# Contracting only the filled rows in the forgetting attention: 16 rows in place of 128 for the meta block, 40 in place of 128 for the decay bias

## What was changed

The products at L2706 contract over the tokens of their key block alone: 16 rows for the first, 128 for the others. `sel8` and `chl` have 40 partitions in place of 128, so that the bias matmul at L2680 contracts over 40 rows. The memset of the first block of `fpt` goes, as the rows it made zero are read no more; the memsets of `sel8` and `chl` write 40 partitions.

```diff
-CUM_HI, CUM_LO, CUM_ROWS = slice(0, 8), slice(32, 40), P
+CUM_HI, CUM_LO, CUM_ROWS = slice(0, 8), slice(32, 40), 40
...
     g.memset(k.fvz[:, :, :, :, :], 0.0)
-    g.memset(k.fpt[:, :, 0, :], 0.0)
...
             for c in range(b + 1):
-                last = mm(k.acc[:, 0, lo:hi], k.fvz[:, i % 2, c, h, :], k.fpt[:, h, c, 0:n],
+                clo, chi = BLOCKS[c]
+                last = mm(k.acc[:, 0, lo:hi], k.fvz[0:chi - clo, i % 2, c, h, :], k.fpt[0:chi - clo, h, c, 0:n],
                           start=(h == 0 and c == 0), stop=(h == 1 and c == b))
```

## The computation

```python
def fox_attention(q, k, v, log_f, key_valid):
    cum = jnp.cumsum(log_f, axis=-1)
    ...
        s = jnp.einsum('bhqd,bhkd->bhqk', q[:, :, start:end], k[:, :, :end]).astype(jnp.float32) * scale
        s = s + cum[:, :, start:end, None] - cum[:, :, None, :end]
        ...
        p = jax.nn.softmax(jnp.where(allowed, s, -jnp.inf), axis=-1)
        outs.append(jnp.einsum('bhqk,bhkd->bhqd', p.astype(v.dtype), v[:, :, :end]))
```

## The kernel as it stood

| | before |
|---|---|
| time, median of 3 runs | 2067.6 us (2066.09 to 2074.26) |
| profiled execution, its own time | 2067.6 us |
| its span | 2065.7 us |
| mean granted TensorE clock | 0.958 |
| TensorE matmul busy | 1930.2 us, 93% |
| TensorE weight load busy | 1872.9 us, 91% |
| VectorE, ScalarE, GpSimd busy | 1408.2, 912.8, 100.4 us |
| share of the chain that ended last | TensorE 74%, VectorE 12% |
| attention stretch of layer one, 1004.00 to 1068.90 us | TensorE busy 63.55 of 64.90 us |

### One profiled run, no edit

The page is one execution under the profiler, slowest core; times in us unless marked ns, Lnnn a source line. Parts: engine busy times, 40 slices in busy tenths (PEclk is TensorE's granted clock), DMA queues, the critical chain, the costliest instruction groups (busy, mean ns, idle before and its releaser), DMA issues.

```text
span 2065.7 us, 36763 instructions
## 1 busy us (share of the span) xinstructions
PE 1930.2 (93%) x14822; PEld 1872.9 (91%) x14822; DVE 1408.2 (68%) x2231; ACT 912.8 (44%) x1371; POOL 100.4 (5%) x164
## 2 busy tenths in 40 slices
PE   7997899998799999999999999999999999889997
PEld 7896789988799989998999999998999889889997
DVE  6996576777666577755766677747775576677764
ACT  3443443443455354433555444435443355444442
POOL 0201021100000000002100000000000210000000
PEclk7998898989899999999999999999999999999999
DMA  8783110005355545543232535543554333353552
GB/s 350 263 308 131 42 42 1 1 1 166 116 189 189 181 140 172 193 153 123 103 109 99 173 135 181 186 166 137 171 193 156 123 103 123 100 194 136 186 201 101
DMA packets 43447, 301.40 MB, mean 146 GB/s; under 512 B 4736, under 2 KB 6928, under 8 KB 11072
## 3 DMA queue, kind: packets, MB, share of 16 engines
q1 hardware_dynamic: 42736, 296.90, 41.2%
q0 software_dynamic: 592, 2.87, 0.4%
HBM read 298.70 MB, written 1.05 MB: 145 GB/s over the span
## 4 chain that ended last, share of the span: by engine, by line
PE 74%; DVE 12%; DVEq 5%; ACT 3%; issue 3%; DMA 1%; POOL 0%; ACTq 0%; POOLq 0%; SPq 0%
PE acc L698 20%; PE acc L700 19%; PE acc L699 19%; DVE w_lo L669 3%; ACT w_hi L662 2%; DVEq L845 1%; PE mb L721 1%; PE acc L2033 1%; DVEq L1423 1%; PE mb L2033 1%; PE acc L2706 1%; DVE upd L794 1%; DMA land<-in_w_out 1%; DVE gla_sq L3044 1%; PE mb L2030 1%
## 5 line engine op out<-in xcount | busy, mean ns | idle before, releaser
L698 PE MATMUL acc<-h_hi,w_hi 128*128 128x272 f32 (+1 forms) x2960 | 869.7, 294 | 51.4 <-DVE w_lo L669 25.0
L700 PE MATMUL acc<-h_hi,w_lo 128*128 128x272 f32 (+1 forms) x2960 | 853.2, 288 | 0.0
L699 PE MATMUL acc<-h_lo,w_hi 128*128 128x272 f32 (+1 forms) x2960 | 851.8, 288 | 0.0
L669 DVE TENSOR_TENSOR w_lo<-land,w_hi 128x2048 fp32r<-128x2048 f32 (+2 forms) x251 | 576.8, 2298 | 169.7 <-ACT w_hi L662 169.0
L662 ACT ACTIVATE w_hi<-land 128x2048 fp32r<-128x2048 f32 (+2 forms) x251 | 481.8, 1920 | 472.2 <-PE acc L700 420.7
L698 PEld LDWEIGHTS acc<-h_hi,w_hi 128*128 128x128 f32 x2960 | 567.3, 192 | 65.0 <-DVE w_lo L669 28.7
L699 PEld LDWEIGHTS acc<-h_lo,w_hi 128*128 128x128 f32 x2960 | 566.8, 191 | 2.0 <-issue 0.2
L700 PEld LDWEIGHTS acc<-h_hi,w_lo 128*128 128x128 f32 x2960 | 567.2, 192 | 0.0
L698 PE MATMUL acc<-a_hi,w_hi 128*128 128x272 f32 (+1 forms) x880 | 251.9, 286 | 0.7 <-DVE w_lo L669 0.5
L700 PE MATMUL acc<-a_hi,w_lo 128*128 128x272 f32 (+1 forms) x880 | 250.5, 285 | 0.0
L699 PE MATMUL acc<-a_lo,w_hi 128*128 128x272 f32 (+1 forms) x880 | 250.5, 285 | 0.0
(11 more groups left out here) (545 smaller groups left out, 2527.5 us busy)
## 6 DMA issues: line engine op xcount, KB each, us to landing
land<-in_w_gu SPq DMA_DIRECT2D x110, 1024.0 KB, 4.9
land<-in_w_in SPq DMA_DIRECT2D x65, 1024.0 KB, 4.9
land<-in_w_down SPq DMA_DIRECT2D x40, 1408.0 KB, 6.0
ada_first<-in_w_ada SPq DMA_DIRECT2D x24, 1024.0 KB, 8.2
land<-in_w_ab SPq DMA_DIRECT2D x24, 512.0 KB, 3.6
land<-in_w_out SPq DMA_DIRECT2D x12, 1024.0 KB, 4.9
land<-in_w_in_single SPq DMA_DIRECT2D x6, 512.0 KB, 3.5
const<-in_const POOLq DMA_DIRECT2D x1, 1134.0 KB, 8.9
```

What stands on the lines that cost most here:

```text
L669: k.nc.vector.tensor_tensor(k.w_lo[:, p.par, 0:size * P], k.land[:, p.par, 0:size * P], k.w_hi[:, p.par, 0:size * P].bitcast(F32), ALU.sub ...
L698: mm(out, k.w_hi[:, par, c], hi, start=start, stop=False)
L699: mm(out, k.w_hi[:, par, c], lo, start=False, stop=False)
L700: return mm(out, k.w_lo[:, par, c], hi, start=False, stop=stop)
```

## Forecast, written ahead of the run

TensorE was taken to set the end in the two attention stretches. No gain from shorter rows (0 us) or the memset (0 us), plus 6 us for edges on 2067.6 us, gave 2073.5 us, range 2064 to 2085 us.

## On the chip

Change in run time: +1.6%.

| | before | after |
|---|---|---|
| time, median of 4 runs each | 2068.1 us | 2102.57 us (2096.47 to 2106.78) |
| ratio, 95% interval | | 1.0158 [1.0137, 1.0179] |
| span of the profiled execution | 2065.7 us | 2097.3 us |
| mean granted TensorE clock | 0.958 | 0.953 |
| TensorE matmul busy | 1930.2 us | 1964.0 us |

A forecast was written before the change was run, and what follows sets the result against it.

The forecast's parts named there:

- fewer rows make no matmul shorter: Products at L2706 and bias matmuls at L2680: cutting contracted rows, not columns, was expected to gain 0 us per matmul.
- the memset that went is worth nothing: Two memsets of 0.31 us each, before a point where GpSimd waits 10.64 us for VectorE: 0 us expected.
- the price, if any, is at the edges between short and long rows: Going from 128 rows to few and back: 76 trips, 152 edges, 0.06 to 0.10 us each, 9 to 15 us.
- the size of the term: Price of the 152 edges: 9 to 15 us if paid in full, taken at under half, +6 us.
- a load might hide behind the matmul ahead: Reason at the edges, beside readings possibly being a semaphore's, for taking under half of 9 to 15 us: +6 us.
- The 0.10 us: First 32-row matmul after four 128-row ones starts 0.54 us after their first, 0.10 us more than four 0.111 us steps.
- The 0.06 us: After 16-row transposes the first pair of 128-row matmuls takes 0.51 us, the next 0.45 us, 0.06 us less.
- The strongest way to a slower kernel that the prediction named: Every edge costs 0.10 us and nothing hides it: 2067.6 + 15 = 2083 us; chance of slower 0.34.

## Review

### Why the prediction, 2073.5 us and most likely no difference, was wrong

**The main cause.** TensorE lets the matmul ahead all but run out when the number of contracted rows goes from 128 to 40 or 16, or back, and the load of the next weights, hidden until then, comes only after that. In a step of products the first matmul behind such an edge started 0.09 us late and the second another 0.10 us late. The change put 152 such edges on the engine that sets the end. The two attention stretches went from 157.6 to 181.2 us with the same number of matmuls: 23.6 us of the 32.7 us (1.58%) that the kernel lost, 0.155 us an edge. With the bias matmuls alone cut to 40 rows they lost 10.8 us, with the products alone cut to 16 rows 13.2 us. With the same short matmuls put side by side, so that 80 edges are left, the stretches lost 13.3 us and the kernel 0.50%. With 72 rows in the same places it lost nothing (ratio 0.9995 [0.9979, 1.0012]).

**Right: fewer rows make no matmul shorter.** With 72 rows in place of 128 a product took 274 ns, as against 275. The Trainium skill says it of the weight load ("TensorE: Matmul & The Clock Gate", Step-by-step: what each phase is for): its time scales with the columns, and the row count does not matter. The trace agrees: the load of the bias weights took 0.18 us with 40 rows and 0.19 us with 128.

**Right: the memset that went is worth nothing.** GpSimd waits as long for VectorE behind it as before, 10.65 us against 10.64 us.

**Right: the price, if any, is at the edges between short and long rows, 152 of them.** The Trainium skill ("TensorEngine Tiling (Array Packing)", Key Properties) has it as a rule that a change of tiling mode drains TensorE, and its modes (Available Configurations) have tiles of 128, 64 and 32 rows. If a matmul takes the mode of the smallest tile that holds its rows, which no run here shows by itself, 16 and 40 rows cost at each edge by that rule and 72 rows do not; the runs agree, with 0.155 us an edge and a ratio of 0.9995. Read the same way for its tiles of fewer columns the rule does not fit the trace, where transposes with 16 stationary columns follow 128-column products just in step (0.89 us after eight of 0.111 us); there the measurement decides.

**The step that failed: the size of the term.** The prediction read 0.06 to 0.10 us an edge from two places of the kernel before, and then took under half of the sum, 6 us, because a load might hide behind the matmul ahead. The term measured 23.6 us, 0.155 us for each of 152 edges. Each reading caught only half of an edge. The 0.10 us ran from 128-row matmuls to the first of the 32-row matmuls behind them, at 446.00 us; the next ones, in narrow windows of the timeline of the kernel before, are:

```profile
446.32 0.37 PE L1956 MATMUL mb<-per_head,spread 32*128 32x256 f32 x1
446.54 0.37 PE L1956 MATMUL mb<-per_head,spread 32*128 32x256 f32 x1
```

The second starts 0.32 us after the first, the third 0.22 us after the second: another 0.10 us, and 0.20 us an edge in all, which is what a step of products (0.19 us) and a stretch of bias matmuls behind 272 columns (0.20 us) showed after the change. The 0.06 us began only at the first matmul behind its edge, so it left out the wait ahead of that one, and it was read behind transposes of 16 columns; bias matmuls among 16-column matmuls cost 0.10 us an edge. Of the 152 edges 128 stand in steps that move 128 to 272 columns. Nor did hiding make the price smaller, as the load is the very thing that hides no longer: a bias load that began 0.39 us ahead of the recorded end of the matmuls in front of it began 0.06 us ahead of it after the change. The strongest way to a slower kernel that the prediction named, all edges paid in full, was what happened, at 23.6 us in place of its 15 us.

**What the prediction had no term for.** In the one profiled execution of each, the stretches right behind the attention ran 7.9 us longer at a lower granted clock. The kernel with 72 rows, no slower than before, lost 4.7 us in the same stretches, so this is not shown to be an effect of the change. Over all executions on record the kernel after took 25.6 us more than the kernel before at the same granted clock, so most of the 9 us between 23.6 and 32.7 us fits the clock, which varies between executions of the kernel before as well (2062.54 us at 0.963, 2086.60 us at 0.950). Whether the change lowers the clock at all stays open.

### What to carry to other kernels

Cutting the contracted rows of a matmul that stands among 128-row ones saved no time here and cost 0.1 to 0.2 us each way: leave the zeros in, or keep 72 rows, where this kernel showed no price. If short matmuls are needed, put them side by side, and count the edges, not the matmuls. Size an edge from a place in the trace where the matmuls around it are as wide, and read on to the second matmul behind it: the first starts late, and the second starts late again.

### What was unexpected of the hardware

Few stationary columns cost no such wait: in the kernel before, transposes with 128 rows and 16 columns start 0.89 us after eight products of 128 by 128 at 0.111 us each, just in step, while cutting the rows cost 0.10 to 0.20 us at an edge. And the granted clock fell to 0.50 for 5 us in a stretch in which TensorE was recorded as busy throughout.
